# Expert layers of a decoder step: gathered rows for the eight samples, a dense pass for the 256 prompt tokens, and token tiles as the stationary operand of the down-projection

**Profiler page.** The page is one execution under the profiler, slowest core; times in us unless marked ns, Lnnn a source line. Parts: engine busy times, 40 slices in busy tenths (PEclk is TensorE's granted clock), DMA queues, the critical chain, the costliest instruction groups (busy, mean ns, idle before and its releaser), DMA issues.

```text
span 2404.8 us, 51555 instructions
## 1 busy us (share of the span) xinstructions
PE 2282.4 (95%) x17298; PEld 2132.3 (89%) x17298; DVE 1562.2 (65%) x3501; ACT 1134.6 (47%) x2231; POOL 915.8 (38%) x754
## 2 busy tenths in 40 slices
PE   7979999899989999999999887999899999999997
PEld 6945546799989999999999776999899999999997
DVE  5225444339987999655555644199969997555555
ACT  6523332356644444455555542566544434555554
POOL 5711111279966666000000330789776662000000
PEclk9999999999989999999999989999999999999999
DMA  4588887445544444455555533445444444555552
GB/s 164 165 232 336 326 350 283 147 146 180 182 137 143 140 138 136 155 180 178 183 179 179 185 110 105 142 160 180 148 148 135 137 139 150 182 179 179 182 179 101
DMA packets 105476, 420.78 MB, mean 175 GB/s; under 512 B 12094, under 2 KB 12694, under 8 KB 95930
## 3 DMA queue, kind: packets, MB, share of 16 engines
q1 hardware_dynamic: 92712, 335.25, 42.0%
q0 software_dynamic: 12400, 83.47, 9.6%
q10 hardware_dynamic: 288, 1.08, 0.1%
HBM read 375.11 MB, written 44.63 MB: 175 GB/s over the span
## 4 chain that ended last, share of the span: by engine, by line
PE 74%; DVE 18%; issue 3%; ACT 2%; POOL 2%; DMA 1%; POOLq 0%; DVEq 0%; ACTq 0%; SPq 0%
PE pa L395 47%; PE pb L395 27%; DVE top L1228 4%; DVE top L1225 3%; POOL split L1627 2%; DVE pa L1268 1%; DVE pa L1267 1%; DVE top L1270 1%; DVE scb L1231 1%; DMA raw<-in_units 1%; DVE big L1452 1%; DVE pb L1231 1%; DVE scb L1245 0%; ACT big L896 0%; DVE top L1264 0%
## 5 line engine op out<-in xcount | busy, mean ns | idle before, releaser
L868 ACT CAST split<-raw 128x512 fp32r<-128x512 f32 x1176 | 721.2, 620 | 933.9 <-PE pa L395 656.4
L395 PE MATMUL pa<-xh,split 128*128 128x264 f32 x5280 | 995.2, 288 | 54.5 <-DVE xl L1210 23.8
L1627 POOL TENSOR_TENSOR split<-raw,split 128x512 fp32r<-128x512 f32 x664 | 867.1, 1315 | 319.3 <-ACT split L868 298.1
L395 PEld LDWEIGHTS pa<-xh,split 128*128 128x128 f32 x5280 | 834.4, 191 | 59.6 <-POOL split L1627 30.0
L395 PE MATMUL pa<-xl,split 128*128 128x264 f32 x2640 | 754.7, 286 | 0.0
L1217 DVE TENSOR_TENSOR split<-raw,split 128x512 fp32r<-128x512 f32 x512 | 354.3, 693 | 302.0 <-ACT split L868 302.0
L395 PEld LDWEIGHTS pa<-xl,split 128*128 128x128 f32 x2640 | 505.3, 191 | 0.0
L395 PE MATMUL pa<-wsplit,split 128*128 128x264 f32 x3072 | 416.5, 284 | 6.6 <-DVE wsplit L1363 6.6
L395 PE MATMUL pb<-wsplit,split 128*128 128x264 f32 x3072 | 414.9, 284 | 0.0
L395 PEld LDWEIGHTS pa<-wsplit,split 128*128 128x128 f32 x3072 | 391.9, 189 | 6.9 <-issue 6.9
L395 PEld LDWEIGHTS pb<-wsplit,split 128*128 128x128 f32 x3072 | 390.7, 188 | 0.0
(11 more groups left out here) (242 smaller groups left out, 1615.6 us busy)
## 6 DMA issues: line engine op xcount, KB each, us to landing
raw<-in_units SPq DMA_DIRECT2D x636, 512.0 KB, 3.3
big<-in_state_in POOLq DMA_DIRECT2D x20, 1024.0 KB, 8.6
out_state_out<-big POOLq DMA_DIRECT2D x20, 1024.0 KB, 7.4
halves<-in_state_in POOLq DMA_DIRECT2D x12, 1024.0 KB, 9.4
out_state_out<-halves POOLq DMA_DIRECT2D x12, 1024.0 KB, 6.8
out_c_prompt<-big POOLq DMA_DIRECT2D x4, 1024.0 KB, 5.1
bias_rows<-scb POOLq DMA_DIRECT2D x1, 3072.0 KB, 39.3
big<-in_skeys POOLq DMA_DIRECT2D x2, 1024.0 KB, 7.4
```

Source lines behind the costliest of these rows:

```text
L395: return pe.matmul(out, lhs, rhs, start=start, stop=stop)
L868: nc.scalar.copy(split[:, 2 * (n % 2) + half, 0, :], ring[:, slot, half * 512:(half + 1) * 512]).then_inc(high_done, 1)
L1627: nc.gpsimd.tensor_tensor(split[:, v, 1, :], ring[:, (a + k) % RING, o], split_f[:, v, 0, :], ALU.subtract).then_inc(low_done["pool"], 1)
```

**Timings so far.**

| | us |
|---|---|
| median of 3 runs | 2412.91 |
| lowest, highest | 2409.19, 2412.99 |
| the profiled execution | 2406.63 |
| its span, first to last instruction | 2404.8 |
| TensorE busy | 2282.4 (95%) |
| VectorE busy | 1562.2 (65%) |
| ScalarE busy | 1134.6 (47%) |
| GpSimd busy | 915.8 (38%) |

**Computes.**

```python
def peer(x, w_q, subkeys, u, v):
    q = (xt @ w_q).reshape(T, P_HEADS, 2, D_KEY // 2)
    sc = jnp.einsum('thpc,hpnc->thpn', q, subkeys).astype(jnp.float32)
    top_s, top_i = lax.top_k(sc, P_TOPK)
    cand = top_s[:, :, 0, :, None] + top_s[:, :, 1, None, :]
    cand_idx = top_i[:, :, 0, :, None] * N_KEYS + top_i[:, :, 1, None, :]
    best_s, best_pos = lax.top_k(cand.reshape(T, P_HEADS, P_TOPK * P_TOPK), P_TOPK)
    idx = jnp.take_along_axis(cand_idx.reshape(...), best_pos, axis=-1)
    gate = jax.nn.softmax(best_s, axis=-1)
    ...
        ub = jnp.take(u, ib, axis=0)
        a = jax.nn.gelu(jnp.einsum('td,ted->te', xb, ub), approximate=False)
        vb = jnp.take(v, ib, axis=0)
        return jnp.einsum('te,ted->td', a * gb, vb)
```

**Modification.** The eight samples leave the dense pass. The choice works on two prompt tiles as before; the samples are scored as 64 rows, one for each head and sample, from a padded copy of their queries (`q_pad`), and chosen ahead of the prompt tiles (`choose_samples`). Their 128 experts per sample become row numbers (`pick_u`, `pick_v`), and POOL gathers these rows of U and V from HBM during the down-projection, eight transfers of 512 KB for U and eight for V in each layer (`gather`). The sample's x is turned and spread over the partitions by TensorE, VectorE takes the dot products with the U rows, ScalarE the gelu, and TensorE adds up the V rows. All that is placed between units of the down-projection, at fixed unit numbers (`XS_AT` to `YS_TURN_AT`).

The dense pass has 256 token columns instead of 264 and 32 gate sets instead of 33. In the down-projection 128 tokens are stationary and 512 features move: 12 matmuls a unit. The result then lies with tokens on partitions, so it is copied to SBUF (`y_t`) and turned by 16 transposes ahead of the norm.

```diff
-SETS = T // 8
+SETS = TP // 8
+ROWS_S = PH * NSM
...
+XS_AT = 12
+DOTS_AT = 56
+COEF_AT = 76
+YS_AT = 100
+YS_TURN_AT = 108
...
-TILES = [(0, P), (P, P), (TP, NSM)]
+TILES = [(0, P), (P, P)]
...
+    u_rows = big[:, 2048:2048 + NSM * D].rearrange("p (t d) -> p t d", d=D)
+    v_rows = big[:, 10240:10240 + NSM * D].rearrange("p (t d) -> p t d", d=D)
+    y_s = big[:, 2048:2048 + D]
+    y_t = scb[:, 2048:4096].rearrange("p (a d) -> p a d", d=D)
+    U_ROWS_FREE = (2048 + NSM * D) // TP
+    V_ROWS_FREE = (10240 + NSM * D) // TP
+    turned_bank = [pb[:, 0, :], pb[:, 1, :], pa[:, 0, :], pa[:, 2, :]]
...
-                x_tile(pa[:, i % 2, 0:T], "pool", it * (2 * RING) + (low0 + 2 * i + 2), n_split(base) + i)
+                x_tile(pa[:, i % 2, 0:TP], "pool", it * (2 * RING) + (low0 + 2 * i + 2), n_split(base) + i, n=TP)
+            pe.wait_ge(sem("q_padded"), L + 1)
+            for p in range(2):
+                for h in range(PH):
+                    last = mm(scores_s[:, p, :], q_pad[:, (2 * h + p) * ROWS_S:(2 * h + p + 1) * ROWS_S],
+                              skeys[:, 2 * h + p, :], h == 0, h == PH - 1)
+            last.then_inc(sem("scores_done"), 1)
...
-            pe.wait_ge(sem("gates_applied"), n0 + SETS - 2)
-            gate_set(n0 + SETS - 1, 0)
-            for i in range(SPREAD_TO, NK):
-                u_unit(0, i)
...
-            def y_unit(low_count, w_count, k, first=False, last=False):
-                pe.wait_ge(sem("w_low"), w_count)
+            def y_unit(it, k, first=False, last=False):
+                pe.wait_ge(sem("w_low"), it * RING + (NK * L + k + 1))
                 for half in range(2):
-                    pe.wait_ge(low_done["dve"], low_count - 1 + half)
-                    for c in range(4):
-                        out = (pa, pb)[half][:, c, 0:T]
-                        ins = three(out, 2 * (k % 2) + half, c * P, wsplit[:, k, 0, :], wsplit[:, k, 1, :], first, last)
+                    pe.wait_ge(low_done["dve"], it * (2 * RING) + (low0 + 2 * k + 1 + half))
+                    v = 2 * (k % 2) + half
+                    for a in range(2):
+                        out, tokens = pa[:, 2 * a + half, :], slice(a * P, (a + 1) * P)
+                        mm(out, wsplit[:, k, 0, tokens], split[:, v, 0, :], first, False)
+                        mm(out, wsplit[:, k, 0, tokens], split[:, v, 1, :], False, False)
+                        ins = mm(out, wsplit[:, k, 1, tokens], split[:, v, 0, :], False, last)
                     ins.then_inc(halves_used, 1)
+            def y_units(a, b):
+                with pe.Fori(a // RING, b // RING) as it:
+                    for k in range(RING):
+                        y_unit(it, k)
             for k in range(RING):
-                y_unit(low0 + 2 * k + 2, NK * L + k + 1, k, first=(k == 0))
-            with pe.Fori(1, NK // RING - 1) as it:
-                for k in range(RING):
-                    y_unit(it * (2 * RING) + (low0 + 2 * k + 2), it * RING + (NK * L + k + 1), k)
+                y_unit(0, k, first=(k == 0))
+            y_units(RING, XS_AT)
+            for part, v in enumerate((xh_f, xl_f)):
+                for k in range(DC):
+                    last = mm(pb[0:NSM, 2 * part + k // 4, (k % 4) * P:(k % 4 + 1) * P], v[:, k, TP:T], ident)
+            last.then_inc(sem("xs_turned"), 1)
+            y_units(XS_AT, DOTS_AT)
+            pe.wait_ge(sem("xs_high"), L + 1)
+            pe.wait_ge(sem("xs_low"), L + 1)
+            for t in range(NSM):
+                n = DOTS_AT + 2 * t
+                if t >= 2:
+                    pe.wait_ge(sem("dot_done"), NSM * L + t - 1)
+                for half in range(2):
+                    last = mm(pb[:, 2 * (t % 2) + half, :], pick_x[0:VROWS, t, :],
+                              xs[0:VROWS, half * 512:(half + 1) * 512])
+                last.then_inc(sem("x_spread"), 1)
+                for i in range(2):
+                    y_unit(n // RING, n % RING + i)
+            y_units(DOTS_AT + 2 * NSM, YS_AT)
+            pe.wait_ge(sem("coef_ready"), L + 1)
+            pe.wait_ge(sem("v_gathered"), 16 * NSM * (L + 1))
+            for half in range(2):
+                for r in range(2):
+                    for g in range(4):
+                        last = mm(pb[32 * g:32 * g + 32, half, :], coef[:, r, g, :],
+                                  v_rows[:, 4 * r + g, half * 512:(half + 1) * 512], r == 0, r == 1)
+            last.then_inc(sem("ys_done"), 1)
+            y_units(YS_AT, YS_TURN_AT)
+            pe.wait_ge(sem("ys_kept"), L + 1)
+            for c in range(DC):
+                last = mm(pb[:, 2, c * NSM:(c + 1) * NSM], y_s[:, c * P:(c + 1) * P], cst("fold_y"))
+            last.then_inc(sem("ys_turned"), 1)
+            y_units(YS_TURN_AT, NK - RING)
             for k in range(RING):
-                n = NK - RING + k
-                y_unit(low0 + 2 * n + 2, NK * L + n + 1, k, last=(k == RING - 1))
+                y_unit(NK // RING - 1, k, last=(k == RING - 1))
             unit[0] += NK
+            for half in range(2):
+                pe.wait_ge(sem("y_kept_act"), 2 * L + half + 1)
+                pe.wait_ge(sem("y_kept_dve"), 2 * L + half + 1)
+                for c in range(4 * half, 4 * half + 4):
+                    for a in range(2):
+                        o = (c % 2) * TP + a * P
+                        last = pe.transpose(turned_bank[c // 2][:, o:o + P], y_t[:, a, c * P:(c + 1) * P], ident)
+                    last.then_inc(sem("y_turned"), 1)
...
+            y_feed(RING, XS_AT + RING)
+            act.wait_ge(sem("xs_turned"), L + 1)
+            act.wait_ge(sem("xs_cleared"), L + 1)
+            nc.scalar.copy(xs[0:NSM, :], pb[0:NSM, 0:2, :].rearrange("p b n -> p (b n)")).then_inc(sem("xs_high"), 1)
+            y_feed(XS_AT + RING, COEF_AT)
+            act.wait_ge(sem("dot_done"), NSM * (L + 1))
+            nc.scalar.activation(dots_g, dots, ACT.Gelu).then_inc(sem("dots_gelu"), 1)
+            y_feed(COEF_AT, YS_AT + RING)
+            act.wait_ge(sem("ys_done"), L + 1)
+            nc.scalar.copy(y_s, pb[:, 0:2, :].rearrange("p b n -> p (b n)")).then_inc(sem("ys_kept"), 1)
+            y_feed(YS_AT + RING, NK - RING)
...
+            act.wait_ge(halves_used, 2 * (n0 + NK))
+            for half in range(2):
+                nc.scalar.copy(y_t[:, 0, half * 512:(half + 1) * 512], pa[:, half, :]).then_inc(sem("y_kept_act"), 1)
...
+            if units is None:
+                dve.wait_ge(sem("ys_turned"), li // 2 + 1)
+                V.tensor_tensor(x[:, :, TP:T], pb[:, 2, 0:DC * NSM].rearrange("p (c t) -> p c t", t=NSM),
+                                res[:, :, TP:T], ALU.add)
             for c in range(DC):
                 if units is not None:
                     dve.wait_ge(units_used, _before(units + c + 1, "pe"))
-                out = pa[:, c % 4, 0:T] if units is not None or c < 4 else pb[:, c % 4, 0:T]
-                V.tensor_tensor(x[:, c, :], out, res[:, c, :], ALU.add).then_inc(sem("ln_sum"), 1)
+                    out, o = pa[:, c % 4, 0:T], x[:, c, :]
+                else:
+                    dve.wait_ge(sem("y_turned"), DC * (li // 2) + 2 * (c // 2) + 2)
+                    out, o = turned_bank[c // 2][:, (c % 2) * TP:(c % 2 + 1) * TP], x[:, c, 0:TP]
+                V.tensor_tensor(o, out, res[:, c, 0:T if units is not None else TP], ALU.add).then_inc(sem("ln_sum"), 1)
...
+        def choose_samples(L):
+            choose(ROWS_S, 1, scores_s, top_s_s, top_iu_s, top_iu_s.bitcast(F32), best_s_s, best_u_s, rank_f_s,
+                   sel_i_s, sel_j_s, gsum_s[:, 0:1])
+            r = slice(0, ROWS_S)
+            link(V.scalar_tensor_tensor(sel_i_s[r], sel_i_s[r], float(NK), sel_j_s[r], ALU.mult, ALU.add))
+            pick_row(0, sel_i_s)
...
+            link(V.memset(q_pad, 0.0))
             dve.wait_ge(evacuated, peer_groups[L] - NK)
+            q_at = q_pad[:, 0:1]
+            diag = bass.AP(q_at.tensor, q_at.offset, [q_at.ap[0], [2 * ROWS_S + NSM, PH], [ROWS_S, 2], [1, NSM]])
+            V.tensor_copy(diag, pq[:, :, TP:T].rearrange("p (h two) t -> p h two t", two=2)).then_inc(sem("q_padded"), 1)
+            dve.wait_ge(sem("scores_done"), 3 * L + 1)
             link(V.tensor_copy(iota_p, iota))
-            choose(L, 0, P)
+            choose_samples(L)
+            choose_tile(L, 0)
...
-            choose(L, 1, P)
-            choose(L, 2, NSM)
...
+            V.tensor_copy(gate_s, pb[:, 3, NSM:2 * NSM])
+            V.tensor_scalar(pick_u, pb[:, 3, 0:NSM], float(L * NK * NK), None, ALU.add)
+            V.tensor_scalar(pick_v, pb[:, 3, 0:NSM], float(U_V[L] * P), None, ALU.add).then_inc(sem("picks_kept"), 1)
+            V.tensor_copy(turned[:, :, :], pb[:, 0:3, 0:TP]).then_inc(sem("choice_kept"), 1)
...
+            y_feed(0, XS_AT)
+            V.memset(coef, 0.0)
+            zeros = ones[0:32].rearrange("p (o n) -> p o n", o=1).to_broadcast([32, DC, P])
```

(37 more changed lines are left out.)

234 lines of the change are left out of this document (139 added, 95 removed).

**Outcome.** New time over old: 0.977, so faster.

The changed kernel takes 2356.3 us (median of 4 runs, 2354.92 to 2358.1), the kernel before 2412.57 beside it. The ratio is 0.977, with a 95% interval of 0.9753 to 0.9787: 56.3 us faster, 28.1 a layer. The forecast was 2352. The profiled execution has a span of 2356.3.

The account below looks back on a forecast made before the run. The prediction took TensorE as three quarters of the chain of waits and VectorE as a fifth. Its terms summed to -30.0 us a layer, -60 for two: 2346.6 from the profiled execution, 2352 on the median, range 2319 to 2408.

Parts of the forecast that it names:

- The choice: Choice of experts: samples chosen ahead of the first tile, so TensorE's 10.9 us idle and slow restart go; -11.3 us a layer.
- Units of U: U units before and beside the gates: 24 matmuls a unit lose 8 columns each; -8.3 us a layer.
- Last gate set: End of the gates: 33 sets become 32, one being 1.8 us of TensorE; -2.0 us a layer.
- Down-projection: Down-projection: 12 matmuls of 512 columns at 224 ns replace 24 of 264, 2.69 against 2.90 a unit; -27.0 us a layer.
- Sample work: TensorE's queue in the down-projection: turning x, spreading it, summing V rows and folding add 14.8 us a layer (13.4 to 16.5).
- the clearing: VectorE in the down-projection: clearing the spread operands takes 2.8 to 4.8 us against 1.0 to spare; +1.5 a layer.
- Turning back: End of the down-projection: copies, 16 transposes and handoffs delay the norm sums to 2.9 us after the last matmul; +2.3.
- Gathers: POOL's queue in the down-projection: sixteen 512 KB transfers a layer overlap with the units and cost 0.
- 512 columns don't stream: Down-projection rival: at 420 ns a matmul each layer gets 301 us longer, 2954 us in all; chance 0.07.
- Overlap: Down-projection rival: consecutive 512-column matmuls overlap until the feed bounds a unit at 1.81 us, 2126 us; chance 0.01.
- Late gathers: Down-projection rival: U gathers land one behind the other in 69 us, TensorE idles 26 a layer, 2408 us; chance 0.15.
- the pitch is not set by columns: Rival in U: 121 ns is a floor of weight loads, units stay at 2.90 us, 2344 us in all; chance 0.08.

Follow-up runs that it names:

- the second execution: The changed kernel run once more with no edit, against the kernel before: 2356.58 us, ratio 0.9778.

**Why the prediction held, step by step.**

The forecast was 30.0 us a layer; the runs give 28.1.

- **The choice, -11.3.** Right, a little low. VectorE is done 40.9 us earlier where I had 46, and 11 were needed. The stall and its restart measured by themselves are 13.2 a layer. The 1.5 that I kept for the exponentials are 0.34. The padded copy cost 0.6 for 0.5 (a wait of 2.23 where it was 1.59). Some -12.5.
- **Units of U, -8.3.** The sum is right, its parts less so: 64 x (2.902 - 2.842) = 3.8 where I had 5.1, and 32 x (7.58 - 7.44) = 4.5 beside the gates where I had 3.2. My reason, that VectorE's products are long whatever their columns, held for one of the two (1.23 for 1.19) and not for the other (0.99 for 1.11).
- **Last gate set, -2.0.** What is left of the stretch from the idle time ahead of the scores to the start of the down-projection: it shrank by 461.1 - 439.9 = 21.2 in layer 0 (512.48 to 973.60 before, 516.20 to 956.13 now), and the two points above make 20.8. In layer 0 the samples' scores came at a lower granted clock, 0.68 (5.34 us; 3.68 in the second execution), which takes back 1.7. So 0.4 to 2.1.
- **Down-projection, -27.0.** This is the term that was mis-sized: 128 x (2.912 - 2.720) = 24.6. The unit before is 2.912 rather than 2.90 (its slow start is 2.8 us and not the 4 that I took off), which adds 1.5, but the pitch at 512 columns is 226.7, not 224, which takes away 128 x 12 x 2.7 ns = 4.1. The step that failed is carrying the 10.7 ns over from 264 columns and from the V projection. Within this stage it is 13.3, at 256 and at 512 columns. The stage's own 11.3 at 264 columns would have missed it as well.
- **Sample work, +14.8, and the clearing, +1.5.** Measured 15.6 together. Turning 3.59 for 3.8, the sum 3.57 for 4.0, folding 1.70 for 2.0; spreading 7.0 for 5, over even the 6.7 of the dear end: the change of kind that I read into the earlier trace rows costs some 0.4 a spread. The clearing cost TensorE nothing: the turning of x lies ahead of its next units, and the feed caught up meanwhile.
- **Turning back, +2.3.** 2.7 - 0.59 = 2.1.
- **Gathers, 0.** Right, with 26.5 us to spare.

The measured parts, -12.5 - 8.3 - 1 - 24.6 + 15.6 + 2.1, give -28.7 and two layers 57, against 56.3. So close an agreement is partly luck, since most parts are read in layer 0 of single executions. From the norm's sums ahead of the expert part to those behind it, the two profiled executions differ by 27.0 us in layer 0 and by 25.0 in layer 1, where the kernel before had no slow start to lose; and the profiled execution of the kernel before is 6 us below the median.

**The rivals.** That 512 columns don't stream is out: 226.7 ns is under the 243 at which the change would have lost. Overlap is out as well: 226.7 ns lies above the 213.3 of the columns. The Trainium skill (TensorE: Matmul & The Clock Gate, Back-to-back issue gap) gives about 131 ns a matmul for a stream of 512-column pairs of weight load and matmul, and columns plus 2.5 ns for a single warm one. At 226.7 ns this stream agrees with neither, and is 11 ns above the second. Late gathers did not come, but the run with the dots at unit 40 shows the mechanism at 10 a layer. I gave it too much weight, since I had no row for how gathers overlap. Whether VectorE holds up their issue, which I left open, shows there too: in each layer the first four issues, beside a working VectorE, take 1.00 to 1.10 us, and the last four, while it waits, 0.93 or 0.94. So it costs about 0.1 us an issue, which delays nothing here. That the pitch is not set by columns was half true in a way that I did not see: from 264 to 256 columns this stage gave 0.033 us a unit, and the units of U 0.060, where columns alone would give 0.08.

**What to carry to other kernels.**

In these streams a matmul costs its columns and a part of 10 to 13 ns, so the way to shorten a stream that is already dense is to make each matmul longer, and a small group of rows that stands in the way of that can be worth taking out and doing by itself. The fixed part moves with the stage and with the number of columns, so measure it at the new length before you build on it. Work that you put between the units costs more than its columns, about 0.4 us for each change of kind and back. Where a dense engine idles a few us between stages, look whether the next stage's first operand is only queued behind the last one's tail: here moving a handful of instructions gave a fifth of what the whole rewrite gave.

**What was not expected of the hardware.**

- The fixed part of an fp32r matmul differs by stage at the same 256 columns: 10 ns in the V projection, 11.7 in the units of U, 13.3 in the down-projection, with either operand stationary, and with three or six matmuls in a row in one bank. In the down-projection it is 11.3 at 264 columns.
- Eight gathers of 512 KB landed together in 16.6 us with the feed stopped and in 21.6 beside the stream of units, with medians of 7.5 and 8.6 each.
- After a wait of the same 3.19 us, the same stream lost 1.6 us in one execution and 2.9 in another; without the wait, none. Behind a wait of 3.30 the kernel before lost 2.8 in layer 0 and none in layer 1.
- Between units, two matmuls of 512 columns cost 0.87 us with the units behind them, where the columns alone are 0.43. Two more in the same spread cost only 0.47, so the extra comes with the change of kind. What in the change costs it stays open.
